# A hybrid decoder step: one TensorE loop for each kind of expert, stationary router weights, norms finished chunk by chunk

## The chip, the cores and the metric

The kernel runs on one core of a Trainium2 chip. The metric is device time in microseconds (us) of one execution; the time before is the median of three runs.

## What is computed

One inference step through two trunk layers, in float32, for a prompt group (one sequence of 256 tokens) and a sample group (8 sequences of 4 tokens) that share all weights. Model width is 1024.

```python
# every sub-layer: x += gate * f(RMSNorm(x) * (1 + scale) + shift), scale, shift and gate from the condition c
# layer 0: attention heads and RWKV-7 heads from one projection, then a dense SwiGLU (width 2816)
# layer 1: a causal pooling mixer, then a top-2-of-8 mixture of SwiGLU experts (width 3584):
    logits = jnp.einsum('btd,de->bte', h, router_w).astype(f32) + router_b
    top_v, top_i = lax.top_k(logits, TOP_K)
    gates = jax.nn.softmax(top_v, axis=-1)
    ...
    for e in range(N_EXPERTS):
        y = y + combine[..., e:e + 1] * swiglu(h, wg[e], wu[e], wd[e]).astype(f32)
```

The updated x of both groups is returned, with the new keys, values and states of the mixers.

## The kernel before

The 288 tokens (256 prompt, 32 sample) lie as columns: `xT` and `hT` hold 8 chunks of 128 channels by 288 tokens. Each engine has its own program, written out by hand; order across engines is by counting semaphores.

**Norms.** There are four (numbers 0 to 3); 1 stands before the dense SwiGLU, 2 before the pooling mixer, 3 before the experts. ScalarE squares the chunks and TensorE sums them; VectorE reads the mean square (`mean_of`, line 2216); ScalarE takes the inverse root by Ln and Exp (`inverse_root`, lines 1859 and 1860). VectorE then multiplies all chunks by the root at once (line 2220), applies gain and shift to the sample columns (lines 2228 and 2229) and to each chunk's prompt columns (line 2232), and counts `h_ready` once a chunk. After norm 2 ScalarE goes on to copy the state rows of the pooling mixer (line 2128), on which GpSimd waits, and products of the condition with the modulation weights (`ada`, the helper line 1838), which TensorE then folds into columns.

**Router and plan.** TensorE takes `hT` as stationary operand, in three blocks of tokens, and the router weights (8 columns) as moving operand, 24 products (line 1800). VectorE adds the bias (line 2663) and picks two experts for each token. Meanwhile TensorE turns the rows of h (line 1806, six groups), then ranks the picks, turns the gate rows and x, and gathers each expert's tokens in two passes. VectorE numbers the tokens (from line 989), writes a plan of the items, and copies half of the gathered columns (line 1095).

**Experts.** The plan is a list of up to 11 items. An item holds a heavy expert (up to 144 or up to 176 tokens: two bodies of code, chosen by `by_kind`), a light one (up to 64 tokens), or both. Every engine loops over the items and, inside one, over four quarters of the expert's width (`ROUNDS`); each round brings its own weights through one set of places in `ring`, filled by SyncE (line 921) as soon as TensorE has freed them. The plan of these inputs has a lone light item, three items with a heavy and a light expert (the first of the larger heavy kind), and a lone light item, in this order; the rest are empty. On TensorE one loop over the quarters serves all items and asks in each round which kinds the item holds (lines 941 to 950); the code of the two heavy kinds stands ahead of that of the light kind. Nearly all products go through the helper at line 1128. One float32 product shows in the trace as two matmul and two weight-load records.

The last engines to finish gather the experts' rows from memory and add them to x.

## Time before, and how to read its profile

| | us |
|---|---|
| median of three runs | 1818.53 (1818.48 to 1818.73) |
| the profiled execution's own time | 1820.28 |
| its span, first to last instruction | 1818.4 |

In the profile an engine's idle time is named by what ended it; "issue" means that the engine waited for nothing that the profile shows. L1128 is line 1128 of the kernel, and a helper's line covers many places in the code, so operations are told apart by their operands and their time. Matmul records are pipelined, and their ends are modelled. PEclk is the granted clock of TensorE as a share of full speed (2.4 GHz), so 0.50 is the lower level, 1.2 GHz. SPq is SyncE's queue of transfers. In the span the gather passes end at 768, and the loop over items runs from 776 to 1791.

### The profile page before, as it was taken

How to read it: one execution, taken by the hardware profiler on the slowest of the kernel's cores; microseconds unless marked ns; L12 is line 12 of the kernel's file. 1: busy time of each engine (PE TensorE's matmuls, PEld its weight loads, DVE VectorE, ACT ScalarE, POOL GpSimd, SP SyncE). 2: the span in 40 equal slices, each digit the busy share in tenths (PEclk: the TensorE clock that was granted, in tenths of full speed). 3: DMA queues.
4: the chain of work that ended last, by engine and by line, in shares of the span. 5: the costliest groups of instructions: out<-in, count | busy, mean ns of one | idle time of the engine just before them, and what ended most of it. 6: DMA issues, size and time to landing. Idle time of an engine off the chain costs nothing.

```text
span 1818.4 us, 28152 instructions
## 1 busy us (share of the span) xinstructions
PE 1672.1 (92%) x11184; PEld 1229.0 (68%) x11185; DVE 357.4 (20%) x752; ACT 229.9 (13%) x458; POOL 91.4 (5%) x142
## 2 busy tenths in 40 slices
PE   5999899889999998887999999999999999999873
PEld 3677676667777765632769788688779778876321
DVE  2225753520111137600000000100000000001002
ACT  2114333210000012200100000100000100000001
POOL 5000420100000004000000000000000000000001
PEclk8999899799999998898999999999999999999987
DMA  9762234742653467079968879899999989999994
GB/s 337 260 239 93 86 94 98 244 153 93 231 185 139 162 231 255 2 274 387 393 241 328 325 266 336 317 316 386 349 340 368 345 317 342 384 349 339 394 387 178
DMA packets 234962, 480.19 MB, mean 264 GB/s; under 512 B 16319, under 2 KB 90435, under 8 KB 234755
## 3 DMA queue, kind: packets, MB, share of 16 engines
q1 hardware_dynamic: 229259, 470.47, 72.0%
q0 software_dynamic: 4080, 5.44, 1.0%
q10 hardware_dynamic: 1552, 3.28, 0.5%
q8 instruction: 52, 0.85, 0.2%
q14 instruction: 19, 0.16, 0.0%
HBM read 472.13 MB, written 7.38 MB: 264 GB/s over the span
## 4 chain that ended last, share of the span: by engine, by line
PE 80%; DMA 6%; DVE 5%; SPq 4%; issue 2%; ACT 1%; ACTq 0%; DVEq 0%
PE bank L1128 79%; DMA ring<-in_moe_w_up 5%; SPq L2821 1%; SPq L2828 1%; SPq L2803 1%; SPq L2813 1%; DMA ring<-in_w_in 1%; DVE wide L2220 0%; DVE wide L2645 0%; DMA ring<-in_state_rwkv 0%; PE bank L734 0%; PE bank L1322 0%; DVE wide L2236 0%; DVE ring L2503 0%; ACT other L767 0%
## 5 line engine op out<-in xcount | busy, mean ns | idle before, releaser
L1128 PE MATMUL bank<-wide,ring 128*128 128x144 f32 (+4 forms) x4560 | 688.1, 318 | 16.8 <-issue 7.1
L1128 PEld LDWEIGHTS bank<-wide,ring 128*128 128x128 f32 (+2 forms) x4560 | 609.4, 184 | 100.5 <-issue 31.5
L1128 PE MATMUL bank<-ring 128*64 128x512 f32 (+4 forms) x1824 | 296.3, 480 | 40.1 <-DMA ring<-in_moe_w_up 26.8
L1128 PE MATMUL bank<-other,ring 128*128 128x144 f32 (+3 forms) x1760 | 269.4, 321 | 0.0
L1128 PEld LDWEIGHTS bank<-other,ring 128*128 128x128 f32 (+1 forms) x1760 | 245.6, 187 | 23.2 <-issue 4.2
L1128 PEld LDWEIGHTS bank<-ring 128*64 128x64 f32 (+2 forms) x1824 | 120.5, 150 | 196.5 <-issue 187.7
L1128 PE MATMUL bank<-ring,other 128*64 128x512 f32 x560 | 128.0, 596 | 8.4 <-ACT other L767 8.4
L840 DVE TENSOR_TENSOR other<-other,bank 64x512 f32<-64x512 f32 (+1 forms) x40 | 24.5, 612 | 441.9 <-ACT other L764 441.9
L1128 PEld LDWEIGHTS bank<-ring,other 128*64 128x64 f32 x560 | 38.4, 137 | 75.4 <-issue 64.3
L858 DVE TENSOR_TENSOR other<-other,bank 128x288 f32<-128x288 f32 (+3 forms) x48 | 20.9, 436 | 339.2 <-PE bank L1128 313.1
L1128 PEld LDWEIGHTS bank<-const,other 64*128 64x128 f32 (+3 forms) x624 | 54.9, 166 | 36.6 <-issue 30.3
L764 ACT ACTIVATE other<-bank 64x512 f32<-64x512 f32 (+1 forms) x40 | 21.6, 540 | 394.5 <-PE bank L1128 382.6
L1128 PE MATMUL bank<-const,other 64*128 64x64 f32 (+4 forms) x624 | 62.4, 264 | 0.9 <-DVE other L840 0.6
L777 ACT ACTIVATE other<-bank 128x288 f32<-128x288 f32 (+3 forms) x48 | 18.9, 396 | 350.1 <-PE bank L1128 331.5
L1838 ACT ACTIVATE other<-bank 128x512 f32<-128x512 f32 (+6 forms) x71 | 35.5, 527 | 154.1 <-PE bank L1128 128.3
L1128 PE MATMUL bank<-ring,silucT 128*32 128x512 f32 x384 | 48.9, 637 | 5.7 <-DMA ring<-in_ada_w 5.7
L2782 POOL TENSOR_TENSOR small<-const 128x1 f32<-128x1 f32 x1 | 0.2, 192 | 1061.5 <-DMA expert_rows<-ring 1061.5
L2598 DVE TENSOR_TENSOR other<-other,bank 128x288 f32<-128x288 f32 x22 | 10.0, 454 | 163.5 <-PE bank L1128 163.5
L2119 ACT ACTIVATE other<-bank 128x288 f32<-128x288 f32 x22 | 9.0, 410 | 214.6 <-PE bank L1128 214.6
L767 ACT ACTIVATE other<-bank 128x256 f32<-128x256 f32 (+1 forms) x40 | 14.3, 357 | 157.1 <-PE bank L1128 157.1
L1128 PE MATMUL bank<-other 128*128 128x288 f32 (+3 forms) x128 | 31.9, 426 | 2.2 <-DVE wide L1095 1.1
L1128 PE MATMUL bank<-wide,const 128*128 128x288 f32 (+1 forms) x82 | 26.3, 461 | 6.4 <-DVE wide L2236 2.4
(364 smaller groups left out, 848.2 us busy)
## 6 DMA issues: line engine op xcount, KB each, us to landing
ring<-in_moe_w_gate SPq DMA_DIRECT2D x32, 2048.0 KB, 8.4
ring<-in_moe_w_up SPq DMA_DIRECT2D x32, 2048.0 KB, 12.8
ring<-in_moe_w_down SPq DMA_DIRECT2D x32, 2048.0 KB, 16.7
ring<-in_ada_w SPq DMA_DIRECT2D x24, 2048.0 KB, 10.5
ring<-in_moe_w_gate SPq DMA_DIRECT2D x32, 1536.0 KB, 11.1
ring<-in_moe_w_up SPq DMA_DIRECT2D x32, 1536.0 KB, 14.8
ring<-in_moe_w_down SPq DMA_DIRECT2D x32, 1536.0 KB, 16.5
ring<-in_w_in SPq DMA_DIRECT2D x5, 2048.0 KB, 9.1
```

The lines of the kernel that those rows point to most:

```text
L764: act.activation(sg[0:HALF, part, 0:P * n], B[part][HALF:P, 0:P * n], ACT.Silu).then_inc(s("moe_silu"), 2)
L767: act.activation(eaT_few[:, j0:j0 + n, :], B[TURN + part][:, 0:n * HALF].rearrange("p (j q) -> p j q", j=n), ACT.Copy).then_inc(s("moe_sil ...
L777: act.activation(sg[:, p % 2, 0:w], B[2 * (p % 2)][:, 0:w], ACT.Silu).then_inc(s("moe_silu"), 3 if p == 3 else 1)
L840: dve.tensor_tensor(ea[0:HALF, part, 0:P * n], sg[0:HALF, part, 0:P * n], B[part][0:HALF, 0:P * n], ALU.mult)\
L858: dve.tensor_tensor(eaT[:, 2 * p:2 * p + n, 0:k], sg[:, p % 2, 0:n * k].rearrange("p (c q) -> p c q", c=n), B[2 * (p % 2) + 1][:, 0:n * k] ...
L1128: return pe.matmul(out, lhsT, rhs, start=start, stop=stop, skip_group_check=True)
L1838: me.give(act.activation(out, in_, ACT.Copy), sem)
L2598: do(TT(ffact[:, i % 2, n % 4, :], ffsilu[:, n % 2, :], banks[f"up{n}"][:, 0:N], ALU.mult), s("act_ready"))
L2803: sp.dma_start(dst, src).then_inc(s(f"slot{place_of(g)}"), 16)
L2813: sp.dma_start(dst, src).then_inc(s("small_loaded"), 16)
L2821: return sp.value_load(pages[0:1, NPG * q + j:NPG * q + j + 1], min_val=0, max_val=a["cache_fox_k"].shape[1] - 1)
L2828: sp.dma_start(dst, src).then_inc(s(sem), 16)
```

## The change

- TensorE's loop over items asks first whether the item has a heavy expert. If not, a loop over four quarters holds the light code alone. Otherwise the heavy kind is chosen once, and its own loop over quarters holds the heavy code, the light code behind a question, and then the heavy rows. The waits on the tokens and on the rows of the item before stand once ahead of the loop. The light code now stands in the program three times, the first ahead of both heavy kinds.
- The router weights are padded to 32 columns, zeroed by GpSimd at the start (SyncE waits for that before it loads them), and stationary; `hT` moves through them, 288 columns at a time, chunk c into rows 32 * (c % 4) of a bank. VectorE copies the bank, and three products with a constant fold the four parts into logits. Of the six groups of transposes one stands ahead of that fold, three behind it, and two behind the ranks.
- In norms 1 to 3 the multiply of all chunks at once is gone. VectorE multiplies the sample columns by the gain before the root is there, and by the root and with the shift after it; each chunk's prompt columns are one operation of x, gain and root, counted in `h_scaled`; ScalarE adds the shift (`shifted`) and counts `h_ready`. ScalarE does these eight shifts straight after the root, ahead of its other work.

```diff
         fbias = sb("fbias", [H, 1])
-        routerw = sb("routerw", [P, DC, NE])
+        routerw = sb("routerw", [P, DC, 32])
         routerb = sb("routerb", [P, NE])
...
         small = sb("small", [P, 64])
+        router_part = tmpT[:, 0, :]
 
...
             with pe.Fori(0, ITEMS) as i:
                 held, many, light, both, x, heavy = slot_of_plan(pe, i)
 
-                with pe.If(held + light > 0):
+                def heavy_item(k):
                     with pe.Fori(0, ROUNDS) as r:
                         first = pe.snap(ROUNDS * x + r, min_val=0, max_val=ROUNDS * ITEMS)
-                        pe.wait_ge(s("xe_ready"), 2 * i + 2)
-                        pe.wait_ge(*after("out_act", 3 * heavy))
-                        pe.wait_ge(*after("out_dve", 3 * heavy))
                         turn = pe.snap(first + r * both, min_val=0, max_val=ROUNDS * ITEMS)
-                        with pe.If(held > 0):
-                            by_kind(pe, many, lambda k: heavy_round(pe, mm, turn, k, heavy))
+                        heavy_round(pe, mm, turn, k, heavy)
                         with pe.If(light > 0):
                             light_round(pe, mm, turn + both)
-                    with pe.If(held > 0):
-                        by_kind(pe, many, lambda k: heavy_rows(pe, k, heavy, ROUNDS * x + ROUNDS + ROUNDS * both))
+                    heavy_rows(pe, k, heavy, ROUNDS * x + ROUNDS + ROUNDS * both)
+
+                with pe.If(held + light > 0):
+                    pe.wait_ge(s("xe_ready"), 2 * i + 2)
+                    pe.wait_ge(*after("out_act", 3 * heavy))
+                    pe.wait_ge(*after("out_dve", 3 * heavy))
+                    with pe.If(held < 1):
+                        with pe.Fori(0, ROUNDS) as r:
+                            turn = pe.snap(ROUNDS * x + r, min_val=0, max_val=ROUNDS * ITEMS)
+                            light_round(pe, mm, turn)
+                    with pe.Else():
+                        by_kind(pe, many, heavy_item)
 
         def gathered(engine, part, odd):
...
 
-            b = banks.open(pe, "route", (s("logits"), 3))
-            for blk, (t0, w) in enumerate(BLK):
-                for c in range(DC):
-                    if blk == 0:
-                        pe.wait_ge(s("h_ready"), 3 * DC + c + 1)
-                    last = mm(b[0:w, NE * blk:NE * (blk + 1)], hT[:, c, t0:t0 + w], routerw[:, c, :], c == 0, c == DC - 1)
+            b = banks.open(pe, "route", once("part_copied"))
+            for c in range(DC):
+                pe.wait_ge(s("h_ready"), 3 * DC + c + 1)
+                last = mm(b[32 * (c % 4):32 * (c % 4) + 32, 0:N], routerw[:, c, :], hT[:, c, :], c < 4, c >= 4)
             last.then_inc(once.give("route_mm"), 1)
-            for n in range(6):
+
+            def rows_of_h(n):
                 t0, w = BLK[n // 2]
                 b = banks.open(pe, f"ht{n}", (s("htok_ready"), n + 1))
                 for c in range(4):
                     last = pe.transpose(b[0:w, P * c:P * (c + 1)], hT[:, 4 * (n % 2) + c, t0:t0 + w], ident)
                 last.then_inc(s("ht_mm"), 1)
+
+            rows_of_h(0)
+            pe.wait_ge(*once("part_copied"))
+            b = banks.open(pe, "logit", (s("logits"), 3))
+            for blk, (t0, w) in enumerate(BLK):
+                last = mm(b[0:w, NE * blk:NE * (blk + 1)], router_part[:, t0:t0 + w], K("fold")[:, 0:NE], True, True)
+            last.then_inc(once.give("logit_mm"), 1)
+            for n in range(1, 4):
+                rows_of_h(n)
 
             pe.wait_ge(*once("picked"))
...
             last.then_inc(once.give("rank_mm"), 1)
+            rows_of_h(4)
+            rows_of_h(5)
...
                 inverse_root(rstd[:, :], s("rooted"))
+
+            def shifted(i):
+
+                shift = modT[i // 2][:, 24 * (i % 2):24 * (i % 2) + 8, :]
+                for c in range(DC):
+                    act.wait_ge(s("h_scaled"), DC * (i - 1) + c + 1)
+                    v = hT[:, c, 0:NP]
+                    me.give(act.activation(v, v, ACT.Identity, bias=shift[:, c, 0:1]), s("h_ready"))
 
...
             root(1)
+            shifted(1)
...
             root(2)
+            shifted(2)
...
             root(3)
+            shifted(3)
...
                 do(TS(rstd[:, :], banks[f"ms{i}"][:, 0:N], 1.0 / D, RMS_EPS, ALU.mult, ALU.add), s("ms_read"))
                 if i == 3:
                     mods_late()
+                if i:
+                    hs = by_seq(hT[:, :, NP:N])
+                    do(TT(hs, by_seq(xT[:, :, NP:N]), spread(gainT[i][:, :, 1:9], 3, NT), ALU.mult))
                 dve.wait_ge(s("rooted"), i + 1)
-                do(TT(hT[:, :, :], xT[:, :, :], spread(rstd[:, :], 1, DC), ALU.mult))
+                if i == 0:
+                    do(TT(hT[:, :, :], xT[:, :, :], spread(rstd[:, :], 1, DC), ALU.mult))
 
             def by_seq(ap):
                 return ap.rearrange("p c (b t) -> p c b t", t=NT)
...
             def modulated(i):
 
                 hs = by_seq(hT[:, :, NP:N])
-                do(TT(hs, hs, spread(gainT[i][:, :, 1:9], 3, NT), ALU.mult))
+                if i:
+                    do(TT(hT[:, :, NP:N], hT[:, :, NP:N], spread(rstd[:, NP:N], 1, DC), ALU.mult))
+                else:
+                    do(TT(hs, hs, spread(gainT[i][:, :, 1:9], 3, NT), ALU.mult))
                 do(TT(hs, hs, spread(mod(i, 0)[:, :, 1:9], 3, NT), ALU.add))
                 for c in range(DC):
                     v = hT[:, c, 0:NP]
+                    if i:
+                        me.give(STT(v, xT[:, c, 0:NP], gainT[i][:, c, 0:1], rstd[:, 0:NP], ALU.mult, ALU.mult), s("h_scaled"))
+                        continue
                     me.give(TS(v, v, gainT[i][:, c, 0:1], mod(i, 0)[:, c, 0:1], ALU.mult, ALU.add), s("h_ready"))
 
...
             dve.wait_ge(*once("route_mm"))
+            do(dve.tensor_copy(router_part, banks["route"][:, 0:N]), once.give("part_copied"))
+            dve.wait_ge(*once("logit_mm"))
             for blk, (_, w) in enumerate(BLK):
-                me.give(TT(logit[0:w, blk, :], banks["route"][0:w, NE * blk:NE * (blk + 1)], routerb[0:w, :], ALU.add), s("logits"))
+                me.give(TT(logit[0:w, blk, :], banks["logit"][0:w, NE * blk:NE * (blk + 1)], routerb[0:w, :], ALU.add), s("logits"))
             dve.wait_ge(s("logits"), 3)
...
             me.step(pool.memset(silucT[:, :, :], 0.0), once.give("silucT_zero"))
+            me.step(pool.memset(routerw[:, :, :], 0.0), once.give("routerw_zero"))
...
                            (fbias[:, :], a["fox_f_bias"].rearrange("o h -> h o")),
-                           (routerw[:, :, :], a["moe_router_w"][0].rearrange("(c p) e -> p c e", p=P)),
+                           (routerw[:, :, 0:NE], a["moe_router_w"][0].rearrange("(c p) e -> p c e", p=P)),
                            (routerb[:, :], a["moe_router_b"].to_broadcast([P, NE])),
                            (pages[:, :], a["page_table"].rearrange("b j -> (b j)").unsqueeze(0))]
+            sp.wait_ge(*once("routerw_zero"))
             for dst, src in small_loads:
```

## Rows read from the trace of the kernel before

**Rows 1.** The page's part 3: transfer queue, packets, MB, share of 16 engines.
```profile
q8 instruction: 52, 0.85, 0.2%
```

**Rows 2.** The chain of waits in the expert loop: start us, us, what.
```profile
1025.60 0.34 ACT other L767
1025.98 70.73 PE bank L1128 x442
...
1693.60 16.88 DMA ring<-in_moe_w_up
```

**Rows 3.** TensorE in order of time, expert loop; idle time before in brackets.
```profile
775.91 1.97 PE L1128 MATMUL bank<-ring 128*64 128x512 f32 x4 [7.72 <-issue]
...
933.79 3.68 PE L1128 MATMUL bank<-ring 128*64 128x512 f32 x8 [3.48 <-issue]
...
957.57 2.65 PE L1128 MATMUL bank<-wide,ring 128*128 128x176 f32 x16
...
1176.23 13.98 PE L1128 MATMUL bank<-wide,ring 128*128 128x144 f32 x112 [2.14 <-issue]
```

**Rows 4.** All engines in order of time, norm 1.
```profile
391.78 1.28 ACT L2119 ACT_TABLE_LOAD   x1
391.86 2.56 DVE L2220 TENSOR_TENSOR wide<-wide,rstd 128x2304 f32<-128x2304 f32 x1 [2.33 <-ACT rstd L1860]
...
395.38 2.67 DVE L2232 TENSOR_SCALAR wide<-wide,gainT,modT 128x256 f32<-128x256 f32 x8
...
395.94 8.31 PE L1128 MATMUL bank<-wide,ring 128*128 128x288 f32 x24 [6.97 <-DVE wide L2232]
```

**Rows 5.** Busy time by stretches: PE, PEld, DVE, ACT, POOL, PEclk, DMA share, GB/s.
```profile
394.00:396.00 2.00, 0.07 (x1) 0.10 (x1) 1.89 (x5) 0.00 (x0) 0.00 (x0) 0.50 0.00 0
...
724.00:726.00 2.00, 2.00 (x11) 2.00 (x11) 0.00 (x0) 0.00 (x0) 0.00 (x0) 0.50 0.00 0
...
770.00:772.00 2.00, 0.00 (x0) 0.00 (x0) 0.97 (x2) 0.00 (x0) 0.00 (x0) 0.50 0.02 4
```

**Rows 6.** All engines in order of time, norm 2 and the pooling mixer.
```profile
681.20 1.01 ACT L2128 ACTIVATE other<-bank 128x480 f32<-128x480 f32 x2
...
682.10 0.60 ACT L1838 ACTIVATE other<-bank 128x512 f32<-128x512 f32 x1
...
682.84 1.93 PE L1128 MATMUL bank<-const,other 128*128 128x9 f32 x16
...
687.71 1.39 POOL L2759 COPY other<-wide 128x256 f32<-128x256 f32 x1 [333.25 <-DVE wide L2232]
...
696.42 2.19 PE L1128 MATMUL bank<-wide,other 128*128 128x288 f32 x8
...
711.38 0.19 DVE L2242 TENSOR_TENSOR wide<-wide,small 128x32 f32<-128x32 f32 x1
```

**Rows 7.** All engines in order of time, router to second gather pass.
```profile
719.82 7.92 PE L1128 MATMUL bank<-routerw,wide 128*128 128x8 f32 x48 [3.88 <-DVE wide L2232]
...
727.67 4.73 PE L1806 MATMUL bank<-const,wide 128*128 128x128 f32 x24
727.85 0.30 DVE L2663 TENSOR_TENSOR low<-bank,routerb 128x8 f32<-128x8 f32 x3 [5.91 <-PE bank L1128]
...
730.22 0.18 DVE L2672 TENSOR_TENSOR low<-low 128x24 f32<-128x24 f32 x1
...
732.24 1.96 PE L1128 MATMUL bank<-low,const 128*128 128x8 f32 x18
...
734.31 0.17 DVE L989 COPY low<-bank 128x8 f32<-128x8 f32 x1 [3.71 <-PE bank L1128]
...
754.34 13.85 PE L1128 MATMUL bank<-other 128*128 128x288 f32 x46 [1.15 <-DVE wide L1095]
```

**Rows 8.** Groups of instructions by shape: count, busy us, mean ns, idle before.
```profile
L1940 ACT ACTIVATE ring<-ring,small 128x256 f32<-128x256 f32 x8 | 3.6, 502 | 7.6 <-DVE small L2430 7.6
...
L2360 DVE COPY other<-bank 128x288 f32<-128x288 f32 x12 | 5.5, 458 | 52.4 <-PE bank L1128 52.4
L2236 DVE SCALAR_TENSOR_TENSOR wide<-wide,modT 128x256 f32<-128x256 f32 x8 | 3.9, 485 | 0.3
```

More of the change, by code:

```diff
@@ L204 @@
                "packed k_ready q_ready vs_ready pb_ready pk_ready um_read sas_ready ys_ready gn_centred "
-               "mix_ready exts_zero ext_done picked top_ready placed planned numbered weighted y2 y0 y1"),
+               "mix_ready exts_zero ext_done part_copied picked top_ready placed planned numbered weighted y2 y0 y1"),
     "scalar": ("siluc c_copied lf_exp lf_ln wl_tanh gl_sigmoid kk_squared kk_rooted qk_squared qk_rooted "
                "so_copied fst_copied gn_squared gn_rooted gate_spread top_exped scaled2 scaled0 scaled1"),
-    "tensor": ("c_turned vec_turned vec2_turned lf_turned last_turned um_mm so_mm fst_mm route_mm rank_mm"),
-    "gpsimd": ("vrow_zero silucT_zero last_zero lf_spread hats s0t_scaled tables_zero pad_zero"),
+    "tensor": ("c_turned vec_turned vec2_turned lf_turned last_turned um_mm so_mm fst_mm route_mm logit_mm rank_mm"),
+    "gpsimd": ("vrow_zero silucT_zero routerw_zero last_zero lf_spread hats s0t_scaled tables_zero pad_zero"),
 }
```

## The prediction

> **What bounds the kernel now.** I read the page's queues, then the chain of waits, the order of time on each engine around the edited lines, the clock by stretches, and last the groups for prices. In the chain, a round of a paired item (one heavy and one light expert) is TensorE's: 442 half-products (a float32 product is two records) in a row for 70.73 us, one 0.34 us hand-over by ScalarE, and the next round; a round of a lone light expert is a weight transfer of 16.88 us [rows 2]. So in the twelve paired rounds only fewer or faster products help, and in the lone light rounds only an earlier start. The products themselves are not edited in the expert loop. What the edit can touch there is the time between them. TensorE's order of time shows where that is [rows 3]: 7.72 us before the first light product at 775.91, 3.48 us at 933.79 where the first heavy round hands to its light round, 2.14 us at 1176.23 between two items. All are "issue", a wait for nothing that the trace records. At 957.57, the second time round the same loop, the row names no idle time: all later rounds run without a gap. The branches of a warm round therefore cost nothing that shows. Only first arrivals cost.
>
> Outside the loop three stretches have TensorE waiting or working slowly: the norm before the dense SwiGLU [rows 4], the norm before the pooling mixer [rows 6], and the last norm with the router [rows 7].
>
> **First norm, lines 2216 to 2232.** The root is done just before 391.86; the wide multiply takes 2.56 us, the two sample multiplies until 395.38, the first chunk follows, and TensorE begins at 395.94, 4.08 us after the multiply began [rows 4]. The edit removes the wide multiply, moves one sample multiply ahead of the root, where VectorE waits anyway, and leaves two (0.96 us between 394.42 and 395.38), then one three-operand multiply per chunk and one ScalarE shift. Their nearest rows are 485 ns and 502 ns [rows 8]. With two hand-overs of 0.08 us the first chunk is ready after 0.96 + 0.49 + 0.08 + 0.50 + 0.08 = 2.11 us: 1.97 us sooner. Later chunks come every 0.33 us (2.67 over 8, row 395.38) to 0.49 us; TensorE takes them at 0.69 us each (8.31 us for 24 half-products, two a chunk, [rows 4]), so it is not starved. The clock was at 0.50 when it began [rows 5]: if the same stretch stays slow, the lead is worth half, 1.0 us; if the shorter pause keeps the clock up, the 24 half-products take 3 x 2.19 = 6.6 us, as 8 of this size do at 696.42 [rows 6], and 1.7 us comes on top, 3.7 in all. I take 2.0. The table load of 1.28 us [rows 4] could move before the shift; it would run while ScalarE waits 1.45 us for its first chunk, so I cost it at nothing. VectorE and the transfers are idle enough behind this for the 2.0 us to pass through the SwiGLU, which is products throughout.
>
> **Second norm.** Here ScalarE has other work. Today it copies the pool rows at 681.20 straight after the root, then the first modulation product at 682.10, and TensorE folds that at 682.84 [rows 6]. VectorE can begin at 681.4. The edit queues eight shifts ahead of these copies, each of which waits for VectorE. Eight chunks at about 0.42 us (between 0.33 and 0.49) end at 681.4 + 0.96 + 3.36 + 0.66 = 686.4; the two pool copies (1.01 us) end at 687.4; the first modulation copy (0.60 us) at 688.0. TensorE's fold goes from 682.84 to 688.1, 5.25 us late, and all behind it on TensorE with it: the pool products from 696.42 to 701.7. They take 4 x 2.19 = 8.8 us, so the last is done at 710.4, and its residual about 1.0 us later, at 711.4; today the last residual starts its last step at 711.38. So what VectorE gains (its pooling starts 1.2 us earlier) is lost to TensorE, which becomes last: break-even. GpSimd starts at 687.4 rather than 687.71, since it waits for the pool copies too. But the pause of 5.2 us is long: after the 7.0 us pause before 395.94 the clock was 0.50 [rows 4, 5]. Seven microseconds at half speed would cost 3.5 us of work. I take +2.0 us, between -0.2 and +4.0.
>
> **Third norm and router.** Today 48 half-products of 8 columns run 7.92 us from 719.82, at a granted clock of 0.50 [rows 5, 7]; logits start at 727.85; the picks are done at 730.40, but the ranks start only at 732.24, since six groups of transposes (4.73 us) stand in front. The wide multiply began 4.08 us before the first router product, as in the first norm, at 715.7. After the edit the last shift is done 0.96 + 3.36 + 0.66 = 5.0 us after that, at 720.7, and eight products of 288 columns keep pace with the chunks; the last adds 0.3 to 0.7 us. A copy of 128x288 out of the bank is 0.46 us [rows 8]; three products of 8 columns are 6 half-products at 0.165 (7.92 over 48), 1.0 us. Logits then start at 723.4, 4.4 us sooner; one group of transposes hides beside the copy. Picks at 723.4 + 2.55 = 725.95; three groups of transposes (0.79 each) end at 725.8; ranks start at 726.1 and take 2.0 to 3.0 us, so VectorE reads them at 728.2 to 729.2, where it reads them today at 734.31: 5.1 to 6.1 us. VectorE's plan then sets TensorE's second gather pass (754.34, released by its copy, [rows 7]). TensorE's own remainder (two transpose groups, gate rows, six returns, 6.4 to 7.4 us) starts the first gather pass near 736, 3.4 to 4.4 us sooner, and it still ends before VectorE's copies. I take 5.0 us, between 3.4 and 6.1.
>
> **Expert loop.** At 770 the transfers are still (share 0.02, [rows 5]), all weights of the first round are there, so an earlier start moves all that follows. The 7.72 us lie on a jump over both heavy kinds to the light code. With the light loop first there is none to pass: 2.2 us like the 2.14 us between later items, a gain of 5.5 us (0 if the wait has another cause). In a paired item the light code now follows its heavy code at once; the 3.48 us goes (again 0 to 3.48). Against it: the light code exists three times, so the loop is longer, by two light rounds; leaving the light loop now jumps over both heavy loops, a place never visited: one first arrival, 3.5 us by the row it is nearest to (0 to 3.5). More such arrivals, at up to three other changes of kind, cost 3.5 us each; I take none of these and keep 10.5 us for the range. The waits moved out of the rounds are on counts that stand for the whole item, and nothing queues behind them. The zeroing of the router weights on GpSimd and SyncE's wait for it fall in the first microseconds, where SyncE is still issuing large weight loads; nothing.
>
> Sum: -2.0 + 2.0 - 5.0 - 5.5 - 3.5 + 3.5 = -10.5 us on the profiled execution's 1820.28 us, which stands 1.75 us above the median of the runs, so 1818.53 - 10.5 = 1808.0.
>
> **Rivals.**
> Code that no longer stays loaded (the other side). If a round of the longer loop must fetch its code again, each of the twelve paired rounds pays 3.48 us: +41.8, less the 10.5: 1850. It decides from about four such rounds on. Against it: today's round already jumps forward over one kind and back, without a gap at 957.57 [rows 3], and the instruction queue moved 52 packets in the whole run [rows 1], far from one for each jump of twenty rounds. The new round is a shorter stretch in one piece. The Trainium skill (Runtime: NRT & Kernel Launch, Instruction fetch mechanics) says that a taken branch whose target lies outside the current two pages must wait for a fetch; by that rule every round of today would show a gap, and the trace shows one on the first arrival alone. Chance 0.08.
> Arrivals at every change of kind. Four at 3.5 us in place of one eat the gains of the loop and the norms: -10.5 + 10.5 = 0, 1818.5. For it: a longer loop has to drop something. Chance 0.12.
> The two long issue waits are no jumps, and stay. Then the loop gives nothing: -2.0 + 2.0 - 5.0 = -5.0, 1813.5. For it: the trace names no releaser. Against: both vanish the second time the same code runs. Chance 0.15.
> The second norm costs more: the held-up folds with a long slow stretch, +7 us rather than +2: 1813. Against: the slow stretch after the longer pause cost TensorE 1.7 us. Chance 0.10.
>
> **How the numbers follow.** My forecast, 1803 to 1813 around 1808.0, has 0.55. A measurement tells a difference from none at about 0.2%, 3.6 us: faster means under 1814.9. The forecast and most of the third and fourth rivals lie there: 0.74. Same takes the second rival and the rest of these: 0.15. Slower: the first rival and the second's worse half: 0.11. The range goes down by the larger bounds (3.7, -0.2 and 6.1, no arrival in the loop: -19.0, or 1799.5) to 1800 and up to the second rival, 1818.
>
> **What would show it.** Right: the first light product about 2 us after the gather; no idle at the first change from heavy to light; logits about 4 us after the first router product; TensorE idle some 5 us before the folds of the second norm; a gap of some 5.6 us (2.14 + 3.5) from the first light item to the first heavy round. Wrong: "issue" gaps inside later rounds, or before each item; a first light product that still waits 7 us; half clock through the pool products.

## The result, and the profile after

The changed kernel takes 1855.72 us (median of four, 1855.43 to 1857.42) against 1818.63 beside it: a ratio of 1.0205, 95% interval 1.0187 to 1.0223. It is slower by about 2%, where faster was forecast. The profiled span went from 1818.4 to 1853.6 us.

Cut into stages by rows that both traces have (VectorE's read of the mean square in norms 1, 2 and 3, the end of the last gather pass, the first light product, the end of the last light product), the difference sits in one place:

| stage, us | before | after | change |
|---|---|---|---|
| start to norm 1 | 389.07 | 386.11 | -2.96 |
| norm 1 to norm 2 | 289.54 | 286.79 | -2.75 |
| norm 2 to norm 3 | 34.35 | 38.98 | +4.63 |
| norm 3, router, gather | 55.23 | 48.93 | -6.30 |
| gather to first light product | 7.72 | 3.74 | -3.98 |
| the five items | 1014.81 | 1061.33 | +46.52 |

The first row is not the change: in thirteen of the sixteen profiled runs of this study it lies between 384.4 and 390.5, with either code of the loop; the other three (e7, e9 and e13, below) put 196 instructions and more ahead of norm 1. The next three sum to -4.4 us; the sum had -5.0 for them. The fault is the loop over items. First its chain of waits (start us, us, what):

```profile
1164.05 0.69 DVE other L883
1164.74 19.36 issue
1184.10 61.58 PE bank L1135 x430
...
1439.00 19.17 issue
1458.16 61.09 PE bank L1135 x430
...
1712.57 11.19 issue
1723.76 20.09 PE bank L1135 x94
```

After the last heavy rows of each paired item TensorE waits 11 to 19 us for nothing that the profile names. TensorE's order of time, the rows that answer to [rows 3]:

```profile
764.55 13.39 PE L1135 MATMUL bank<-ring 128*64 128x512 f32 x56 [3.74 <-issue]
...
874.48 35.74 PE L1135 MATMUL bank<-wide,ring 128*128 128x176 f32 x224 [7.62 <-issue]
...
926.86 10.96 PE L1135 MATMUL bank<-ring 128*64 128x512 f32 x56
...
1184.10 30.25 PE L1135 MATMUL bank<-wide,ring 128*128 128x144 f32 x224 [20.09 <-issue]
```

The first light product starts 4 us sooner and the first change from heavy to light (926.86) has no idle time left; rounds inside an item follow each other without a gap, as before. But leaving the lone light item costs 7.62 us, where before it cost 2.87:

```profile
879.93 33.67 PE L1128 MATMUL bank<-wide,ring 128*128 128x176 f32 x224 [2.87 <-issue]
```

The change to the second paired item costs 20.09 us (2.14 before). The four pauses between the five items sum to 59.5 us (7.62, 20.09, 19.89 and 11.91). Before, these and the 3.48 us at the first change from heavy to light were 12.8: 46.7 more now. The page says which queue moved:

```profile
q8 instruction: 67, 1.10, 0.3%
```

Fifteen transfers of instructions more than [rows 1], 16.4 KB each (1.10 MB over 67). The records of TensorE's sequencer, which the views leave out, hold the branches. In both runs a taken one lasts 0.17 to 0.25 us (two of 0.34 and 0.35 apart), one not taken 0.07 to 0.09, and a few are much longer. The head is the two dozen instructions with which the loop over items begins:

```
         start us  lasted us
before     771.07  3.77 head to light code      927.48  5.17 first heavy to light
after      864.34  6.26 out of the light loop   1162.22 6.30 end of item   1168.67 7.34 back to the head
          1436.58  6.33 back to the head        1449.87 7.39 head to the smaller heavy kind
          1710.15  6.41 back to the head
```

Two long branches (8.9 us) became six (40.0 us); behind the three that lead back to the head stands a gap of 4.4 us between two instructions in a row just inside it. Within each of the six a transfer of instructions starts (at 868.1, 1166.0, 1171.8, 1440.4, 1453.1 and 1714.0). So code is arriving, and, but for the first of the six, not for the first time: the places that the other five lead to had run before.

Norm 1 and the router came out as drawn. Norm 2 (rows that answer to [rows 6]), in order of time and then by stretches with the granted clock in the column behind the five engines:

```profile
680.34 1.00 ACT L2155 ACTIVATE other<-bank 128x480 f32<-128x480 f32 x2
...
681.96 3.55 PE L1135 MATMUL bank<-const,other 128*128 128x9 f32 x16 [4.78 <-ACT other L1855]
...
685.45 6.36 PE L1135 MATMUL bank<-ring,silucT 128*32 128x512 f32 x32
```

```profile
684.00:688.00 4.00, 4.00 (x20) 2.02 (x23) 3.86 (x5) 0.00 (x0) 3.74 (x4) 0.50 0.00 0
688.00:692.00 4.00, 4.00 (x27) 1.05 (x19) 3.86 (x5) 0.71 (x2) 3.75 (x4) 0.63 0.00 0
```

The folds wait 4.78 us for ScalarE's copies, which now stand behind eight shifts; then the clock stands at 0.50, and 32 half-products take 6.36 us where the same take 3.64 a little later:

```profile
694.51 3.64 PE L1135 MATMUL bank<-ring,silucT 128*32 128x512 f32 x32
```

The router, the rows that answer to [rows 7]:

```profile
716.77 3.37 PE L1135 MATMUL bank<-wide,routerw 128*32 128x288 f32 x16 [1.90 <-ACT wide L1889]
...
721.63 0.30 DVE L2703 TENSOR_TENSOR low<-bank,routerb 128x8 f32<-128x8 f32 x3 [0.93 <-PE bank L1135]
...
724.24 2.77 PE L1135 MATMUL bank<-low,const 128*128 128x8 f32 x18 [1.25 <-DVE low L2712]
...
727.12 0.17 DVE L996 COPY low<-bank 128x8 f32<-128x8 f32 x1 [2.73 <-PE bank L1135]
```

From the mean of norm 3 (711.88) to the read of the ranks it is 15.2 us, where it was 21.35 (712.96 to 734.31).

### The profile page after: what moved, and what is told of

Read it like the earlier page. It is cut to its first block, busy times and chain, and to the rows that moved or that the text cites. A ratio compares the mean times of both kernels' runs of the same rounds, so it can differ in the third digit from the quotient of the medians.

```text
span 1853.6 us, 27917 instructions
## 1 busy us (share of the span) xinstructions
PE 1668.3 (90%) x11158; PEld 1223.3 (66%) x11159; DVE 354.3 (19%) x753; ACT 239.8 (13%) x482; POOL 89.7 (5%) x143
## 4 chain that ended last, share of the span: by engine, by line
PE 82%; DMA 6%; issue 5%; SPq 3%; DVE 3%; ACT 2%; ACTq 0%; DVEq 0%
PE bank L1135 81%; DMA ring<-in_moe_w_up 4%; DMA ring<-in_ada_w 1%; SPq L2863 1%; SPq L2870 1%; SPq L2844 0%; DMA ring<-in_state_rwkv 0%; PE bank L735 0%; ACT other L768 0%; ACT L1877 0%; DVE ring L2541 0%; PE bank L1329 0%; SPq L2894 0%; ACT wide L1889 0%; DVE wide L2719 0%
## 5 line engine op out<-in xcount | busy, mean ns | idle before, releaser
L1135 PEld LDWEIGHTS bank<-ring,silucT 128*32 128x32 f32 x384 | 11.3, 119 | 28.4 <-issue 23.2
## 6 DMA issues: line engine op xcount, KB each, us to landing
ring<-in_moe_w_up SPq DMA_DIRECT2D x32, 2048.0 KB, 12.8
```

Of the source, the lines that this page charges most:

```text
L1135: return pe.matmul(out, lhsT, rhs, start=start, stop=stop, skip_group_check=True)
```

## The experiments

Fourteen kernels ran; where no range is given, once. In this table, made from the traces as above and from the program as assembled: the first instruction of TensorE's loop over items and its length in instructions; the stretches of 256 instructions over which the loop reaches (explained below); instruction transfers and long branches (over 1 us), both from the gather to the end; and the time of the five items.

| run | first | length | stretches | transfers | long branches | items, us |
|---|---|---|---|---|---|---|
| before | 10220 | 1710 | 7 | 12 | 2 | 1014.8 |
| after | 10169 | 2151 | 10 | 28 | 6 | 1061.3 |
| e1_norms_router | 10169 | 1710 | 8 | 25 | 5 | 1047.3 |
| e2_loop_only | 10220 | 2151 | 9 | 24 | 6 | 1047.5 |
| e3_pad_600 | 10220 | 2313 | 10 | 30 | 9 | 1060.4 |
| e4_pad_200 | 10220 | 1913 | 8 | 26 | 5 | 1036.5 |
| e5_norms_router_at | 10209 | 1710 | 7 | 12 | 2 | 1015.8 |
| e6_after_at | 10179 | 2151 | 9 | 15 | 3 | 1030.2 |
| e7_before_196 | 10416 | 1710 | 8 | 15 | 3 | 1029.6 |
| e8_norms13_router_at | 10209 | 1710 | 7 | 12 | 2 | 1017.1 |
| e9_before_201 | 10421 | 1710 | 8 | 15 | 3 | 1030.8 |
| e12_two_lights_at | 10274 | 1942 | 8 | 14 | 5 | 1042.4 |
| e13_before_208 | 10428 | 1710 | 8 | 25 | 5 | 1047.8 |
| e14_before_40 | 10260 | 1710 | 7 and 2 instructions | 9 | 2 | 1015.0 |

### Which part loses it?

Theory 1 was that the new loop, with the light code three times, is too long to stay loaded. Rival 2 was that its form costs (separate loops, long ways back). The first two runs part the change.

**e1_norms_router**: the changed kernel with TensorE's loop over items put back.

```diff
-                def heavy_item(k):
-                    with pe.Fori(0, ROUNDS) as r:
...
+                with pe.If(held + light > 0):
+                    with pe.Fori(0, ROUNDS) as r:
...
+                        with pe.If(held > 0):
+                            by_kind(pe, many, lambda k: heavy_round(pe, mm, turn, k, heavy))
```

> All of the change but the expert loop on TensorE, which is the one of before. Theory (the loss is all in the loop over items, whose code no longer stays loaded on TensorE): norm 1 gives some 2.7 us, norm 2 takes 4.6, the router gives 6.3, and the 2.96 us ahead of norm 1 come back if something in the edit made them: 4.4 to 7.4 us faster than before, and between the items the same short gaps as before (3.5 and 2.1 us). Rival (norms, waits or the plan disturb the expert loop, through the start of its transfers or ScalarE): still 30 us or more slower than before.

Measured: 1847.38 us, ratio 1.0155 (1.0138 to 1.0171). Both theories miss. The stages of the norms and the router came out as in the changed kernel (-2.7, +4.7, -6.3), and yet the items took 1047.3 us with a loop that is, instruction for instruction, that of before. TensorE's order of time:

```profile
1174.60 27.70 PE L1129 MATMUL bank<-wide,ring 128*128 128x144 f32 x224 [2.18 <-issue]
...
1438.73 29.83 PE L1129 MATMUL bank<-wide,ring 128*128 128x144 f32 x224 [12.32 <-issue]
...
1509.29 30.38 PE L1129 MATMUL bank<-wide,ring 128*128 128x144 f32 x224 [6.20 <-issue]
...
1713.96 13.73 PE L1129 MATMUL bank<-ring 128*64 128x512 f32 x56 [12.36 <-issue]
```

**e2_loop_only**: the kernel before with the new loop alone.

```diff
-                    with pe.Fori(0, ROUNDS) as r:
-                        first = pe.snap(ROUNDS * x + r, min_val=0, max_val=ROUNDS * ITEMS)
...
+                    with pe.If(held < 1):
...
+                    with pe.Else():
+                        by_kind(pe, many, heavy_item)
```

> The kernel before with TensorE's new loop over items alone. Theory: the whole loss is here and more: first light product some 4 us sooner, first change from heavy to light 3.5 to 5 us sooner, and 10 to 20 us of issue at the end of each paired item: 42 us slower than before, near 1861. Rival (the loss needs the other edits): within 10 us of before.

Measured: 1845.92 us, ratio 1.0155 (1.0139 to 1.0170): slower by 27, not 42; the pauses are there, some shorter (8.51 us before the second paired item, not 20.09). So either half alone loses some 32 us in the items, and both together 46: no sum of two causes. What the two halves share is that TensorE's code moves.

### Length or place?

**e3_pad_600** and **e4_pad_200**: the loop of before, with products behind the rounds that never run (150, or 50; one product is four instructions).

```diff
                         by_kind(pe, many, lambda k: heavy_rows(pe, k, heavy, ROUNDS * x + ROUNDS + ROUNDS * both))
+                    with pe.If(x > 14):
+                        for n in range(150):
+                            mm(banks.tiles[TURN][:, 0:P], ident, ident, True, True)
```

> The kernel before, with 150 products (600 instructions) that never run placed behind the rounds inside the loop over items, under a question that is never true; the loop over items grows from about 1710 to 2310 TensorE instructions, more than the 2155 of the changed kernel, but rounds, kinds and jumps stay those of before. Theory 1 (the extent of the loop is what no longer stays loaded): each pass from an item back to the head waits 10 to 20 us, as in the changed kernel: 30 to 60 us slower than before. Rival 2 (the form of the new loops and its jumps between separate loops cost, whatever the extent) and rival 3 (only code that is really run counts): within 5 us of before.

> The same with 50 products (200 instructions) that never run: the loop over items has about 1910 instructions, longer than before by as much as a light round, but under 8 x 256 = 2048, which is what eight instruction transfers of 16384 bytes hold at 64 bytes each. Theory 1 with a bound near 2048: no change, within 4 us of before. If the bound lies between 1710 and 1910: 30 us or more slower. Rivals 2 and 3: no change.

Measured: 1867.28 and 1840.32 us, against 1818.84. Code that never runs costs as much as code that does, so rivals 2 and 3 fall as sole causes: but for the one jump over the padding, no jump or round differs. But 1913 instructions already lose, and in e1 1710 do; no bound on length fits that. What fits is the place. Code arrives in stretches, one by each transfer of 16.4 KB. Up to the gather TensorE's code runs straight on, and there the trace of before has 257 of its instructions, on average, between the start of one transfer and the next (9515 over 37; 254 to 257 in all sixteen runs). The Trainium skill (Runtime: NRT & Kernel Launch, Instruction fetch mechanics) puts a stretch at 256 instructions, with which the trace agrees, and TensorE's store at 128 KiB, which makes eight of them. Theory 4: the store is a ring of eight stretches; on entering one, TensorE fetches the one behind it into the next slot; a loop stays loaded if its stretches and the one behind them are no more than eight. This rule is inferred. Replaying each program's order of stretches by it, and counting transfers, fixed where the borders lie (at instructions 10176, 10432 and every 256 from there). By them the loop of before reaches over seven stretches. In e1 its first seven instructions stick out over a border into an eighth.

### Place alone

Where the code stands can be moved without any other change: TensorE asks again, at its start, for constants that have landed. Two such questions make one instruction.

```diff
             pe.wait_ge(s("const_loaded"), 16)
+            for n in range(80):
+                pe.wait_ge(s("const_loaded"), 16)
```

**e5_norms_router_at** is e1 with these 80 questions:

> All of the change but the expert loop (the run that came out 28 us slower with the loop of before), and ahead of everything TensorE asks 80 times more for the constants, which have landed by then: 40 instructions, so that the whole of its later code stands 40 instructions further on. Nothing else differs. Theory 4 (place: TensorE keeps eight stretches of 256 instructions in a ring, always fetches the stretch behind the one it enters, and the loop stays loaded only while it lies in seven such stretches; the edits of norms and router made the code ahead of the loop 51 instructions shorter and so pushed the loop's head over a border): no fetch at the later items, 15 instruction transfers after 690 us, 1810 to 1814 us, 5 to 8 us faster than before. Rival 5 (the edits of norms and router themselves, by the size of the program or by what the other engines do, cost the loop its code): about 1847 as without the 40.

Measured: 1814.52 us, ratio 0.9976 (0.9966 to 0.9987), and 15 transfers after 690 us (12 of them from the gather on). Forty instructions ahead took 33 us from e1. TensorE's order of time at the three later items, as before the change:

```profile
1170.03 29.37 PE L1129 MATMUL bank<-wide,ring 128*128 128x144 f32 x224 [2.14 <-issue]
...
1425.69 29.38 PE L1129 MATMUL bank<-wide,ring 128*128 128x144 f32 x224 [2.18 <-issue]
...
1681.31 10.96 PE L1129 MATMUL bank<-ring 128*64 128x512 f32 x56 [2.14 <-issue]
```

**e6_after_at** is the changed kernel with 20 questions, 10 instructions:

> The changed kernel, with 10 instructions (20 more questions for the constants) ahead of TensorE's code and nothing else. Theory 4: its loop is too long for seven stretches, but its head then no longer lies across a border: 17 instruction transfers after 690 us instead of 30, and of the long branches the ones at the end of the first paired item and before the second and third go, the way out of the light loop and the way back after the third stay: 20 to 30 us faster than the changed kernel, 1826 to 1836. Theory 1 (the loop's length alone) and rival 2 (the far jumps of its form): no change, 1856 within 4 us.

Measured: 1824.52 us, ratio to before 1.0039 (1.0024 to 1.0053), 31 us under the changed kernel; 17 transfers after 690 us. Ten instructions are worth 31 us. The way out of the light loop and the way back after the third item still miss, as expected, but so does the end of the first paired item, with one branch where there were two:

```profile
874.42 35.84 PE L1135 MATMUL bank<-wide,ring 128*128 128x176 f32 x224 [7.54 <-issue]
...
1172.57 29.29 PE L1135 MATMUL bank<-wide,ring 128*128 128x144 f32 x224 [8.51 <-issue]
...
1434.02 29.96 PE L1135 MATMUL bank<-wide,ring 128*128 128x144 f32 x224 [8.25 <-issue]
```

**e7_before_196** and **e9_before_201** are the unchanged kernel with 392 and 402 questions:

> The kernel before, with 196 instructions (392 more questions for the constants) ahead of TensorE's code and nothing else. Theory 4: the loop's borders are moved so that the loop over the quarters itself reaches over more stretches than are kept: some 80 instruction transfers after 690 us instead of 15, a missed branch in each paired round: 90 to 150 us slower than before (about 18 missed branches at 6 to 7 us, and as much again for stretches entered before they have come). Rival (place does not matter, only length or form): the questions cost at most some 10 us at the start, nothing later.

> The kernel before, with 201 instructions (402 more questions for the constants) ahead, five more than the 196 that gave one missed branch more. Theory 4, with the border as that run fixed it: now the first instruction of the loop over the quarters stands in one stretch more than the ring of eight can hold beside the rest, so every paired round misses on its way back and again on the way to its code: some 80 instruction transfers after 690 us, some 18 long branches, 90 to 180 us slower than before. Rival (place matters only by a few misses, or the ring is larger): within 25 us of before, as with 196.

Measured: 1839.06 and 1848.00 us. A miss in size: no missed branch in each round, but one, 6.3 us, on the way back in the first round of the second paired item. Of the loss, norm 1 came 4.3 and 10.5 us late (the questions, or the spread of that stage), and the items took 15 to 16 us more. The rule as it stood fetched the stretch behind too early; if that waits until the code is some eight instructions inside a stretch, the replay gives this one missed branch in both. The next two runs were put down by the mended rule.

**e13_before_208** and **e14_before_40** are the same with 416 and 80 questions:

> The kernel before with 208 instructions ahead (416 more questions for the constants), seven more than the run before it, nothing else. Place alone, with the next stretch fetched only from some 8 instructions inside a stretch: 27 instruction transfers after 690 us, missed branches on the way back to the head of the items and to their code, as in the run with the changed norms and the loop of before; from the first light product to the end of the last item 1042 to 1050 us, where the kernel before takes 1014.8. If the edits of norms and router are needed for that loss: as with 201 instructions, one missed branch at the second paired item and 1025 to 1032 us. The questions delay the start by 4 to 11 us besides.

> The control: the kernel before with 40 instructions ahead (80 questions), nothing else. All theories: 12 to 15 transfers after 690 us, 1014 to 1017 us from the first light product to the end of the last item, the whole within 4 us of before.

Measured: 1863.21 and 1815.93 us, against 1819.69 beside them; the items take 1047.82 and 1015.00 us. From the gather on e13 has the 25 transfers of e1 (28 after 690 us, not 27: its late start moved one of the earlier ones past that time). Of its loss, 8.9 us lie ahead of norm 1, as with e7 and e9. Place alone makes the whole loss of e1 (1047.31), on code without any edit, and the control loses nothing:

```profile
1453.41 29.64 PE L1128 MATMUL bank<-wide,ring 128*128 128x144 f32 x224 [12.78 <-issue]
...
1523.78 30.28 PE L1128 MATMUL bank<-wide,ring 128*128 128x144 f32 x224 [6.19 <-issue]
...
1728.69 13.52 PE L1128 MATMUL bank<-ring 128*64 128x512 f32 x56 [12.69 <-issue]
```

These are the three pauses of e1, to half a microsecond.

### Would the new loop pay if it stayed loaded?

**e10_one_kind_shared** and **e11_one_kind_own** have one heavy kind on TensorE, so that either loop, the one of before and the new one, reaches over few stretches (four and five). The other engines keep the smaller kind, so neither computes the whole step, and only the two are compared. The edit of the second:

```diff
-                        by_kind(pe, many, heavy_item)
+                        heavy_item(CAP)
```

> Norms 1 and 3 and the router as changed, norm 2 as before, 40 instructions ahead, and TensorE has one heavy kind only, with 176 columns for every heavy expert (the other engines still use 144 for the smaller kind, so these experts' results are wrong and their rounds longer), in the loop of before: one loop over the quarters for all items. The loop over items is about 980 instructions, under four stretches. Only the comparison with the next run counts. All theories: 50 to 80 us slower than before by the longer products; 2.1 us between items.

> The same with the changed kernel's loops: a loop of its own for the light kind, ahead, and one for the heavy kind with the light code behind it; about 1200 instructions, under five stretches, so that all stays loaded. Theory 4: first light product 3.5 to 4 us sooner, some 5 us more on leaving the light loop the first time, and 2.1 us between all later items: within 4 us of the run before this one. Rival 2 (the form: separate loops, and the jump back over them): 6 to 20 us at each of the three later items, 20 us or more slower than it.

Measured: 1871.81 (1869.80 to 1875.24) and 1875.35 us (1874.86 to 1879.95). Rival 2 falls: the own loops have 1.97 us between later items. First the way out of the light item in e10, then e11:

```profile
867.53 33.68 PE L1129 MATMUL bank<-wide,ring 128*128 128x176 f32 x224 [2.54 <-issue]
```

```profile
869.49 36.27 PE L1135 MATMUL bank<-wide,ring 128*128 128x176 f32 x224 [7.30 <-issue]
...
1161.52 33.68 PE L1135 MATMUL bank<-wide,ring 128*128 128x176 f32 x224 [1.97 <-issue]
...
1450.96 35.35 PE L1135 MATMUL bank<-wide,ring 128*128 128x176 f32 x224 [1.97 <-issue]
```

But it gains nothing either: the first light product comes 3.67 us after the gather, not 7.68, and leaving the light loop costs 7.30, not 2.54, with a slow clock behind it (36.27 us, not 33.68).

**e12_two_lights_at** keeps the loop of before for paired items and gives only the lone light ones a loop ahead, at a place for which the rule gave three long branches, one of them on the way back to the head:

```diff
+                    with pe.If(held < 1):
+                        with pe.Fori(0, ROUNDS) as r:
...
+                            light_round(pe, mm, turn)
+                    with pe.Else():
+                        with pe.Fori(0, ROUNDS) as r:
```

> Norms 1 and 3 and the router as changed, norm 2 as before; TensorE's loop of before for items with a heavy expert, and ahead of it a loop of its own for the lone light items (the light code stands twice, the loop over items has some 1930 instructions), put 105 instructions further on, where theory 4 gives 15 transfers after 690 us and three missed branches: out of the light loop, the first change to the light code, and one way back to the head. Against the kernel with the same norms and the loop of before (1808.9): first light product 4 us sooner, 4.7 more on leaving the light loop, 6 to 7 for the way back: 5 to 9 us slower than it, 1814 to 1818. If the lone loop ahead is worth what the prediction gave it (5.5 less 3.5): 2 us faster than it.

Measured: 1832.57 us, ratio 1.0074 (1.0055 to 1.0093), with five long branches, not three: the way back missed twice, and a branch inside the head lasted 4.39 us. It is 23.7 us over e8 (below), which has the same norms and router, where the rule gave 5 to 9. So the rule told here which places are free of later misses (e5, e8 and e14, ahead of their runs), and not always how many a bad one has.

### Norm 2 as it was

**e8_norms13_router_at**: e5 with the old norm 2.

```diff
             root(2)
-            shifted(2)
...
-                if i:
+                if i % 2:
```

> As the first of these four, but norm 2 as it was before the change (one wide multiply, shift on VectorE, no shifts on ScalarE), so that the folds of the modulation are not held up. If the 4.6 us that the stretch from the mean of norm 2 to the mean of norm 3 grew by is the folds' wait and the slow clock behind it: 3.5 to 5 us faster than the first of these four, 1806 to 1809. If the gain of VectorE in norm 2 hides as much: no difference.

Measured: 1808.86 us (1806.82 to 1809.07), ratio 0.9946 (0.9933 to 0.9959), 5.7 us under e5. Norm 2 to norm 3 takes 34.35 us, as before the change, and the folds follow their copies at once, at full clock:

```profile
675.67 1.93 PE L1129 MATMUL bank<-const,other 128*128 128x9 f32 x16
...
677.53 3.64 PE L1129 MATMUL bank<-ring,silucT 128*32 128x512 f32 x32
```

It has the loop of before and is the fastest kernel here; e5 too is faster than both before and after.

## Why the prediction was wrong

**The step that failed** is the one on the expert loop, "I take none of these and keep 10.5 us for the range": arrivals after the first, at up to three changes of kind, 3.5 us each. There were none at a change of kind inside an item. They came at the item changes, because the head had been dropped when the loop came back to it: 17.95, 17.75 and 9.72 us more than before at the three later items, not 3.5. A missed branch takes 6.3 to 7.4 us here (the 3.48 us row, and the 3.77 and 5.17 us of its kind, were the cheaper ones), two can follow each other, and the next stretch may not have come either.

**The rival that came nearest** had 0.08: "code that no longer stays loaded", 1850. Its end was near the truth, its mechanism was not: it had each of the twelve paired rounds refetch. In the changed kernel no later round inside an item does; [rows 3] at 957.57 were rightly read. What was overlooked is that the loop that must stay loaded is the loop over items, and that "The new round is a shorter stretch in one piece" says nothing of it. Of the section that the prediction weighed there (the Trainium skill, Runtime: NRT & Kernel Launch, Instruction fetch mechanics), the window of two pages is not what the runs show: in the kernel before, a paired round runs in five stretches and more, and after its first pass no branch of it is missed. The 128 KiB that the same section gives TensorE, which the prediction did not weigh, is what they bear out.

**A term that the sum did not have at all**: the router edit replaces 24 products by 11 and adds a wait, which makes TensorE's code 13 x 4 - 1 = 51 instructions shorter ahead of the loop. e1, e5 and e13 show that this shift alone costs some 32 us in the items: the unchanged loop had stood 44 instructions behind a border, and was pushed over it.

**The other terms.** Norm 1: -2.75 us for -2.0, within its bounds. Norm 2: +4.63 for +2.0, above its bound of +4.0; the wait of the folds was right (4.78 for 5.25), the slow clock behind it longer; e8 shows both gone with the old order. Norm 3 and router: -6.30 for -5.0, just beyond the 6.1. These sum to -4.4 for -5.0, and e5, which has just these edits, stands 4.3 us under before, where the third rival put them (1813.5, measured 1814.52). First light product: -3.98 for -5.5. What went is the 3.77 us branch; the 3.74 us that stay are the way through the head itself: 22 instructions in a row from 761.41 to 764.50, with no long branch and no gap over 0.3 us among them. The 2.14 us between later items, from which the prediction took its 2.2, were no measure of that: there products of the item before still run while the head is worked through. First heavy to light: 3.48 us gone, as forecast. Out of the light loop: 4.75 us more and some 2 us of slow clock, for 3.5. So the three loop terms, -5.5 in the sum, come to about zero even where everything stays loaded (e10 and e11: 3.5 us slower with the new form, in medians whose ranges just touch; neither has the 3.48 us change to gain); the rest is place and length.

**What stays open**: what decides, at a bad place, how many branches miss. A replay of the rule as mended, counted from the head of the loop on, gives the transfers of 12 of the 14 programs by which it was drawn up exactly, and those of e13 and e14; e3 differs by four and e12 by two, and in both the number of missed branches is wrong too. The number of slots is well fixed: with seven or nine of them, wherever the borders are put, at most five and eight of the sixteen come out. That the next stretch is fetched some eight instructions in, and where a missed one goes, is no more than what fits. No run has the router edit alone.

## What to carry to other kernels

A loop whose code is nearly as long as the instruction store must be costed by the place of its first and last instruction, and any edit ahead of it on the same engine moves them: before blaming or crediting an edit, look for "issue" pauses at the loop's changes, the packets of the instruction queue and the long branches, and repeat the run with some tens of harmless instructions ahead. A copy of code that saves a jump also pays for its own length, in the loop that encloses it and not only in the one that runs it. And new work on an engine is queued ahead of somebody: eight shifts, 3.3 us together, held up copies that another engine needed for 4.78 us, and the slow clock behind cost nearly as much again (folds 3.55 us for 1.93, half-products 6.36 for 3.64).

## What the chip showed that was not expected

- Forty instructions that do nothing, ahead of the loop, changed the time by 33 us (1847.38 to 1814.52), ten by 31 (1855.72 to 1824.52); 208 ahead of the unmodified kernel cost 33 us in its items.
- Code that is never run takes up place as code that runs does: 50 products behind a question that is never true cost 21.5 us.
- Pauses at the item changes also cost clock, but far less than their length: over 1184 to 1192 us of the changed kernel it was granted at 0.67, and at 1.00 right after, and the 224 half-products behind the pause of 20.09 us took 30.25 us, where they take 27.70 at full clock. A long pause is not needed for that: in e5 they took 29.37 behind a pause of 2.14, with the clock at 0.62 over their first 4 us.

```profile
1184.00:1192.00 8.00, 7.90 (x43) 7.90 (x44) 0.00 (x0) 0.41 (x1) 0.00 (x0) 0.67 0.01 2
1192.00:1200.00 8.00, 8.00 (x68) 8.00 (x67) 0.46 (x1) 0.41 (x1) 0.00 (x0) 1.00 0.05 3
```
